# Delta rule on one core: GpSimd's first splits of the output projection without the wait for the first level of the inverse

## What was changed

One line is removed from `pool_levels`: GpSimd's wait for `g_t` to reach PAIRS, that is for both of VectorE's transposes L2384 of the first level.

```diff
         def pool_levels(pool):
-            pool.wait_ge(*due("g_t", PAIRS))
             loaded(pool, PMO, 0, 0)
             for j in range(4):
                 split_unit(pool, PMO, 0, j, 0)
```

## The program it belongs to

```python
k_beta = k * beta[..., None]
decay = jnp.exp(jnp.where(incl, g[..., :, None] - g[..., None, :], -jnp.inf))
L = jnp.where(strict, jnp.einsum('bhncd,bhnsd->bhncs', k_beta, k) * decay, 0.0)
A = L + jnp.eye(CHUNK_2, dtype=L.dtype)
u = lax.linalg.triangular_solve(A, v_beta, left_side=True, lower=True)
w = lax.linalg.triangular_solve(A, k_beta * jnp.exp(g)[..., None], left_side=True, lower=True)
attn_intra = jnp.einsum('bhncd,bhnsd->bhncs', q, k) * decay
q_decay = q * jnp.exp(g)[..., None]
```

## Baseline

| what | value |
|---|---|
| median of three runs | 1851.91 us |
| the profiled execution | 1852.35 us |
| its span, first to last instruction | 1850.6 us |
| TensorE busy | 1820.0 us, 98% of the span |
| weight loads of TensorE busy | 1489.2 us, 80% |
| GpSimd busy | 1259.3 us, 68% |
| VectorE busy | 885.7 us, 48% |
| ScalarE busy | 510.8 us, 28% |
| mean granted clock of TensorE | 0.996 of full speed |

### Profiler output for the unedited kernel

One profiled execution on the slowest core, in us unless ns is written; L12 is line 12 of the kernel. 1 busy time (PEld: TensorE's weight loads), 2 busy tenths in 40 slices (PEclk: granted clock), 3 DMA queues, 4 the chain that ended last, 5 costly groups with the idle time before them and its releaser, 6 DMA issues.

```text
span 1850.6 us, 25862 instructions
## 1 busy us (share of the span) xinstructions
PE 1820.0 (98%) x8940; PEld 1489.2 (80%) x8940; DVE 885.7 (48%) x1473; ACT 510.8 (28%) x947; POOL 1259.3 (68%) x1262
## 2 busy tenths in 40 slices
PE   9999999999999999999999999999999999999998
PEld 7888888878878788888888877788876778888886
DVE  5166663249974422224116767664454263333721
ACT  3111111137752111112014267453414231111001
POOL 7666666767777777777667865453772677777775
PEclk9999999999999999999999999999999999999999
DMA  5222223232213222223222311101330222232231
GB/s 185 104 81 89 91 91 137 97 119 91 85 68 120 95 110 91 91 106 119 93 91 103 111 50 49 66 25 46 114 108 30 91 80 91 93 110 91 95 110 68
DMA packets 25130, 170.48 MB, mean 92 GB/s; under 512 B 2784, under 2 KB 2912, under 8 KB 6496
## 3 DMA queue, kind: packets, MB, share of 16 engines
q1 hardware_dynamic: 23328, 159.92, 24.5%
q10 hardware_dynamic: 1728, 9.58, 1.4%
HBM read 167.39 MB, written 2.10 MB: 92 GB/s over the span
## 4 chain that ended last, share of the span: by engine, by line
PE 89%; DVE 5%; ACT 2%; issue 2%; POOL 1%; DMA 1%; DVEq 0%; ACTq 0%; POOLq 0%
PE bank L411 20%; PE bank L413 20%; PE bank L412 20%; PE bank L1324 2%; PE bank L1322 2%; PE bank L1323 2%; PE bank L449 2%; PE bank L450 2%; PE bank L451 2%; PE bank L1718 1%; PE bank L1992 1%; PE bank L1720 1%; PE bank L1719 1%; PE bank L2575 1%; PE bank L2577 1%
## 5 line engine op out<-in xcount | busy, mean ns | idle before, releaser
L307 POOL TENSOR_TENSOR weights_lo<-raw_weights,weights_hi 128x512 fp32r<-128x512 f32 (+3 forms) x560 | 753.3, 1345 | 53.2 <-ACT weights_hi L326 7.2
L305 POOL TENSOR_SCALAR weights_hi<-raw_weights 128x512 fp32r<-128x512 f32 (+4 forms) x536 | 358.7, 669 | 433.3 <-PE bank L413 269.5
L411 PE MATMUL bank<-x_hi,weights_hi 128*128 128x512 f32 x1264 | 495.6, 392 | 0.2
L413 PE MATMUL bank<-x_lo,weights_hi 128*128 128x512 f32 x1264 | 491.9, 389 | 0.0
L412 PE MATMUL bank<-x_hi,weights_lo 128*128 128x512 f32 x1264 | 491.9, 389 | 0.0
L411 PEld LDWEIGHTS bank<-x_hi,weights_hi 128*128 128x128 f32 x1264 | 237.3, 188 | 50.5 <-issue 1.7
L412 PEld LDWEIGHTS bank<-x_hi,weights_lo 128*128 128x128 f32 x1264 | 237.3, 188 | 49.6 <-issue 1.0
L413 PEld LDWEIGHTS bank<-x_lo,weights_hi 128*128 128x128 f32 x1264 | 237.2, 188 | 49.6
L1124 DVE TENSOR_TENSOR temps<-bank,rms_rows 128x512 f32<-128x512 f32 x44 | 30.4, 690 | 185.7 <-PE bank L413 185.7
L1114 ACT ACTIVATE ffn_y_hi<-temps 128x512 f32 (+1 forms) x44 | 27.8, 633 | 239.7 <-DVE temps L1127 239.7
L411 PE MATMUL bank<-ffn_y_hi,weights_hi 128*128 128x512 f32 x176 | 68.8, 391 | 0.0
(11 more groups left out here) (491 smaller groups left out, 3222.2 us busy)
## 6 DMA issues: line engine op xcount, KB each, us to landing
raw_weights<-in_ffn_up SPq DMA_DIRECT2D x44, 1024.0 KB, 4.8
raw_weights<-in_a_ug SPq DMA_DIRECT2D x16, 1024.0 KB, 4.8
raw_weights<-in_b_in SPq DMA_DIRECT2D x12, 1024.0 KB, 4.8
raw_weights<-in_ffn_down SPq DMA_DIRECT2D x8, 1408.0 KB, 6.1
raw_weights<-in_ffn_down SPq DMA_DIRECT2D x11, 1024.0 KB, 4.7
raw_weights<-in_a_out SPq DMA_DIRECT2D x8, 1024.0 KB, 4.8
raw_weights<-in_a_v SPq DMA_DIRECT2D x7, 1024.0 KB, 4.8
raw_weights<-in_b_out SPq DMA_DIRECT2D x8, 768.0 KB, 4.2
```

The source lines that it names most:

```text
L305: nc.gpsimd.tensor_scalar(hi, raw, 1.0, 0.0, ALU.mult, ALU.add).then_inc(S("units_hi"), 1)
L307: nc.gpsimd.tensor_tensor(lo, raw, hi.bitcast(F32), ALU.subtract).then_inc(units_ready, 1)
L411: nc.tensor.matmul(ps, wh, xh[:, k, :], start=k == 0, stop=False)
L413: last = nc.tensor.matmul(ps, wh, xl[:, k, :], start=False, stop=k == last_k)
```

## Measured

Run time stayed within half a per cent, up by 0.16%.

The changed kernel takes 1854.84 us in the median, against 1852.17 for the kernel before on the same chip. The ratio is 1.0016 with a 95% interval of 1.0010 to 1.0022, so it is some 3.0 us (1.9 to 4.1) slower by the ratio and 2.7 by the medians, a little under the 0.2% that a measurement of this kernel can tell. The prediction was 1855.6 us in a range of 1853.3 to 1858.5. Nineteen single executions of the changed kernel lie between 1853.1 and 1858.7 us. A twentieth took 7203 us, is listed as slow and isn't in the ratio; no profile of it exists. The profiled one is in the upper part, 1857.11 us with a span of 1855.4, and it shows every step of the forecast.

The account below looks back on a forecast made before the run. TensorE holds 89% of the chain, but VectorE's first level bounds 1211.1 to 1216.8 us. Terms 0 + 2.2 (copies) + 1.5 (clock) = +3.7 us on the median 1851.91 give 1855.6 us, range 1853.3 to 1858.5.

Parts of the forecast that it names:

- The removal gives nothing: GpSimd's splits start 6.99 us earlier, but it idles 22.85 us before L2613 and TensorE's L2544 waits for ScalarE: 0.
- The copies, +2.2 us: VectorE's four first-level L2378 wait for GpSimd's splits: 0, 0.98, 0.25 and 0.98 us; bounds 1.9 to 2.7.
- The prediction's other sum: Same copy sequence, but waiting to the end of the other's row instead of 0.14 us before it: about 3.0 us.
- The pause of 2.8 us: TensorE's pause before the last L2267 grows from 0.60 to about 2.8 us.
- The clock, +1.5 us: TensorE's clock falls at the longer pause; 3.3 us of matmuls lose 0.45 each; bounds 0 to 4.6 us.
- the clock holds: Rival: the copies cost 2.2 us and the granted clock stays at 1.00 through 1230; 1853.8 to 1854.6 us; chance 0.33.
- the forecast's own spread: Main case, copies suffer and the clock falls briefly: 1855.0 to 1856.3 us; chance 0.42.
- the copy doesn't meet GpSimd: Rival: all four L2378 stay below 0.75 us beside GpSimd; 1851.9 us, not slower than before; chance 0.10.
- A fall over a whole spell: Rival: the clock stays down as at 1472, 2.2 + 4.6 = +6.8 us, 1858.7; chance 0.13.
- a gain from steps behind 1217 us: Rival "faster": a step after 1217, such as L2481, no longer suffers from GpSimd; chance 0.02 for more than 0.2%.

Follow-up runs that it names:

- delayed kernel: Kernel before, wait kept, with three more unread VectorE multiplications ahead of L1752: 1855.45 us against 1852.26, again 1856.28 against 1852.01.
- filled pause: Changed kernel with ten unread small products on TensorE while it waits for L1752: 1854.55 us against 1852.08 before; with sixteen, 1855.29 against 1852.26.

## Looking back

### Why the prediction was right, and where not

*The removal gives nothing: right.* L2543 still waits 0.69 us for ScalarE, and GpSimd then idles 32.84 us. At L2543 the profiled execution is 4.74 us behind that of before and at the end of the span 4.8, so the stages behind the levels gave nothing back.

*The copies, +2.2 us: right, with its working.* Predicted 0.74, 1.7, 1.0 and 1.7 us; measured 0.74, 1.72, 0.95 and 1.67. L1752 was forecast near 1218.3 and starts at 1218.42, on a timeline that is some 0.18 us late ahead of the copies. The sum is 2.10 us, by the shift of the last eight L2267. The price came from another line (L1849 and L1845 in the earlier trace rows), on the ground that it reads two tiles as L2378 does. The run with the mask in a bank shows that this was the right ground: with one tile input less the copies take 0.75 us. The prediction's other sum, with waits to the very end of the other's row, gave 3.0 us. The rows again show the release a little earlier: the first L307 ends at 1213.15, and the second copy, which ends at 1213.76 and alone takes 0.74 us, began its own work at 1213.02.

*The pause of 2.8 us: right,* 2.71 us.

*The clock, +1.5 us: right as a mechanism, mis-sized, and wrong as a certainty.* The step that failed is "I take it that the clock falls", with its 3.3 us of work (the row that it was read from has 3.2). In the profiled executions of the changed kernel it fell for longer: 6.1 us of matmuls (1219.16 to about 1225.3) lost 2.46 us, or 0.40 of each, so the rate of 0.45 was near and the length was not. But it doesn't fall in every execution. Behind the same pause the granted clock stayed at 1.00 in both profiled executions of the delayed kernel. So the term is two cases and not one: 2.46 us where the clock falls and nothing where it holds, in about half of the executions each, by the mean clock and the 2.4 us between the halves. That is some 1.2 us on average. The filled pause gives a similar size: it is 2.47 us above before, of which 0.52 is its own cost, and the changed kernel is 2.67 above in its first comparison and 3.22 in the second, which leaves 0.7 to 1.3 us for the clock (each comparison is good to some 1 to 2 us either way, so this is an indication). The forecast's 1.5 was near that average, but as the price of one short fall in every execution, which no execution showed.

With half of the executions on either side, a median falls on the border: 1854.84 lies between the rival "the clock holds" (1853.8 to 1854.6) and the forecast's own spread (1855.0 to 1856.3). The stated range, 1853.3 to 1858.5, holds most executions of both halves, so that the median lies in it doesn't bear out the clock's part of the forecast, and that it came within 0.8 us of 1855.6 is in part luck.

*The rivals.* That the copy doesn't meet GpSimd is refuted by its rows. That the clock holds is true of a part of the executions. A fall over a whole spell, as in the earlier trace rows, didn't show in the two profiled executions: the stretch at 0.50 was 6.7 us long, not 10.2. The slowest ones, 1858.7 and 1859.2 us, weren't profiled. The hope of a gain from steps behind 1217 us came to nothing: the ten L2480 (L2481 before) take 725 to 745 ns, as in the earlier trace rows.

*What stays open.* The delayed kernel lies 3.2 and 4.3 us above before in the median, where its delay is 2.2 and a fall is worth 2.46 when it happens; with 15 of 22 executions in the upper group that would put the median near 4.7. The runs don't say why the first comparison stays so far below. No run shows what decides whether the clock falls in an execution, and no profile of a changed kernel in the lower half shows the clock holding there.

### What to carry to other kernels

Before you let an engine start earlier, look at what runs beside its new place: a GpSimd that only waits may be leaving alone a chain on VectorE that another engine waits for, and VectorE instructions with two operands from SBUF were the ones that paid here. The price can be read from any other place in the trace where such an instruction already meets GpSimd, and one operand in PSUM took it away here. If two steps stand in a row on an engine, put the one that the bottleneck waits for first: that gave 1.16 us here by the rows, where the wait's removal could give nothing.

### What was not expected of the hardware

A GpSimd instruction with only one SBUF input (L305) holds a two-input VectorE copy as well, by 0.31 to 0.46 us, and is held by it (1.07 us where it took 0.62). The prediction had priced this at 0.31 us from another line; here a run shows it with no L307 near.

A pause of TensorE cost more than its length as the trace counts it (the ends of matmuls there are modelled). Without the pause of 0.60 us the 32 L2267 and the start of the next group take 3.66 us (1213.83 to 1217.49) instead of 4.53 (1213.43 to 1217.96), that is 0.87 us less.

The granted clock fell behind a pause of 2.71 and of 2.72 us in two profiled executions and held behind pauses of 2.80 us in two others. In the first it fell between 1218.4 and 1218.5 us, some 2.0 us into a pause that began at 1216.45 (1219.16 - 2.71), in the second at 1218.7, some 2.2 us into one that began at 1216.52; dense matmuls were ahead of both.

A pause as long as that isn't needed. In the profiled execution of the changed kernel the clock also fell behind pauses of 0.69 and 1.14 us, ahead of the L426 at 1349.46 and 1351.31. The kernel before has the same two pauses (L426 at 1344.74 and 1346.58), and its clock held. The stretch of the changed kernel behind the second pause, with the columns as above:

```profile
1351.60:1354.90 3.30, 3.30 (x9) 2.55 (x9) 3.23 (x6) 1.08 (x2) 3.13 (x4) 0.50 0.00 0
```

The same place in the kernel before:

```profile
1340.00:1350.00 10.00, 8.17 (x35) 5.94 (x34) 9.79 (x14) 5.53 (x10) 8.64 (x9) 1.00 0.30 107
1350.00:1360.00 10.00, 8.83 (x43) 7.03 (x42) 8.68 (x14) 2.84 (x5) 6.57 (x7) 1.00 0.30 105
```

The fall costs nothing by the end of the span: the kernel before waits 1.17 us for VectorE a little later, and the changed kernel doesn't. It stands for both places: behind the same pauses the clock fell in one execution and held in another.
